# A decoder step on one core: the sample-state step with its outer products in one block, its keys masked one step later, and the prompt state stored by GpSimd

## The chip, the cores and the metric

The kernel is one program on one core of a Trainium2 chip, all in fp32. The metric is the device time of one execution in microseconds. Times in this text come from one profiled execution and from three timed runs of the kernel before.

The engines go by their names in the profile. PE is TensorE, and PEld its weight loads. DVE is VectorE, ACT is ScalarE, POOL is GpSimd and SP is SyncE. Each works through its own instructions in order and waits on semaphores.

## The reference

The reference is one inference step of two layers, on a prompt of 256 tokens and 8 samples of 4 tokens each (288 tokens in all, 1024 features). The part that matters here is retention with 4 heads. For each head and chunk it computes

```
scores = einsum("bhtd,bhsd->bhts", qi, ki) * decay_mask
inner  = einsum("bhts,bhse->bhte", scores, vi)
cross  = einsum("bhtd,bhde->bhte", qi, r) * xi
r_new  = r * chunk_decay + einsum("bhsd,bhse->bhde", ki * zeta, vi)
```

A head has 256 key features and 512 value features, so a state `r` is 256 x 512 a head, 2 MB for the four heads of one sample. Each of the 8 samples brings its own state, which has to be read, used (`cross`), updated with the outer products of its 4 keys and values (`r_new`) and written back. The prompt starts from an empty state and goes through two chunks of 128 tokens. Then come the group norm, gates, the output projections, and a mixture of 32 experts.

## The kernel before, in words

**Weights and states.** Everything large comes through a ring of four slots of 2 MB. SP loads slot after slot in the order in which PE uses them, and reuses a slot when its user is done. A sample's state is such a slot too: DVE updates it in place, ACT stores it from there, and SP waits for that store to land.

**PSUM.** A table gives each PE result ("tile") a bank. In the token part the tiles take banks 0 to 6 in turn, and bank 7 holds the sum over the samples. Ahead of a matmul into a bank PE waits (`wait_free`) until the tile that had the bank before it has been read.

**The retention steps.** Their order is written out in `layer_steps`: four steps `gr` (gate columns) alternate with `st` 0 to 3; then come `r1 0`, `gb 0`, `st 4`, `y 0`; then for the heads 1 to 3 each `kt`, `sc`, `st` 5 to 7, `r1`, `y`; then `ysum`, `gb 1` and the projections. Every engine walks the same list and does its own part of each step.

- `st i` is sample i. PE multiplies the masked queries `qm` with the state (8 matmuls of 32 output rows, four heads side by side in four column groups), and forms the 8 outer products `kzm` x `vrs` of 32 rows (four heads in four row groups), each of 128 x 512 in a bank of its own. DVE adds each to the decayed state in the ring (L1681).
- `kzm` is the key matrix of the samples times a mask that keeps sample i. POOL makes it (L610), in two buffers in turn.
- `r1 h` and `y h` are the first and the second chunk of head h of the prompt. In `y`, tiles `f0` and `f1` carry the last addition to the prompt state, which DVE adds into `r1` (L1674). After that the state is stored.
- POOL also makes the inverse standard deviation of each chunk (`inverse_root`, L576 and L578).

An `st` step has 8 outer products and the banks in turn are 7. So the last outer product of a step has the bank of the first one, and waits until DVE has read it.

Of the kernel before, what the change touches and what calls it, by code (L numbers as in the profile page):

```python
# [304 lines left out]
def build(nc, stream, consts, params, x_in, c_in, gfin, y_out, state_out, state_sample_out, v_out):  # L305
    f32, i32 = mybir.dt.float32, mybir.dt.int32
    ALU, ACT, AX = mybir.AluOpType, mybir.ActivationFunctionType, mybir.AxisListType
    with ExitStack() as ctx:  # L308
# [38 lines left out]
        def C(name):  # L347
            at, width = CONSTS[name]
            return cst[:, at:at + width]
# [173 lines left out]
        def _(sp):  # L523
# [37 lines left out]
            sp.wait_ge(y_stored, 64)  # L561
            sp.wait_ge(rf_stored, 16 * HEADS * DEPTH)


        @block.gpsimd
        def _(pool):
# [13 lines left out]
            for l in range(DEPTH):  # L580
# [11 lines left out]
                for step in STEPS[l]:  # L592
                    kind, i = step
                    if step == ("v", 1):
                        inverse_root(l, 0)
                        inverse_root(l, 1)
                        n_var = 2
                    elif step == ("lnfold", 1):
                        inverse_root(l, n_var)
                        n_var += 1  # L600
                        pool.wait_ge(ln_ready, l * LN_DONE + LN_DONE)
                        pool.dma_start(row(v_out, l), work[:, VV_AT + 2 * D:VV_AT + 2 * D + 2 * P]).then_inc(v_stored, 16)
                        pool.memset(prm[:, ln_at:ln_at + 2 * D], 0.0).then_inc(qm_zero, 1)
                    elif kind == "st":
                        if i == 0:
                            wait_reads(pool, [(l, ("kts", 0), "t")])
                        for b in range(2) if i == 0 else range(i + 1, min(i + 2, NB)):
                            if b >= 2:
                                wait_made(pool, (l, ("st", b - 2), f"1{HEADS - 1}"))
                            pool.tensor_tensor(kzm[:, b % 2, :], kzs[:, :], C("zetas")[:, b:b + 1].broadcast_to([P, DK]), ALU.mult).then_inc(kzm_ready, 1)  # L610
                    elif kind == "r1":
                        inverse_root(l, n_var)
                        n_var += 1
                    elif kind == "y":
                        inverse_root(l, n_var)
                        n_var += 1
                    elif kind == "ysum":
                        inverse_root(l, n_var)
                        n_var += 1
                    elif kind == "o":  # L620
                        for f in range(max(1, 4 * i), min(4 * i + 4, KT - 1)):
                            pool.wait_ge(square_ready, norm_of(l, 2) * KT + f + 1)
                            if f > 1:
                                pool.drain()
                            pool.tensor_tensor(square[2][:, 0, :], square[2][:, 0, :], square[2][:, f, :], ALU.add).then_inc(sum_ready, 1)
# [8 lines left out]
                with pool.If(number > 0):  # L634
                    wait_made(pool, (l, ("pair", 0), f"g{KT // 2 - 1}"))
                    with pool.Fori(0, number) as n:
# [8 lines left out]
                        pool.dma_start(ovd[:, 0:2 * D], halves[bass.ds(l * LAYER_SLOTS + dn, 1), bass.ds(half, 1), :, :].rearrange("s q p w -> (s q p) w")).then_inc(over_down_loaded, 16)  # L645
            pool.wait_ge(v_stored, 16 * DEPTH)
            for r in range(RING):
                if _stores[r]:
                    pool.wait_ge(state_stored[r], 16 * _stores[r])
# [3 lines left out]
        def _(pe):  # L653
# [106 lines left out]
            for l in range(DEPTH):  # L760
                for step in STEPS[l]:
# [103 lines left out]
                    elif kind == "st":  # L865
# [5 lines left out]
                        state = cut(slot(l, step)[:, :], HEADS, 2, DV)  # L871

                        def outer(dt):
                            for h in range(HEADS):
                                wait_free(pe, (l, step, f"{dt}{h}"))
                            for h in range(HEADS):
                                key = (l, step, f"{dt}{h}")
                                made(mm(ps[bank(key)][:, :], kzm[32 * h:32 * h + 32, i % 2, dt * P:dt * P + P],
                                        vrs[32 * h:32 * h + 32, :], True, True), key)

                        for dt in range(2):
                            for h in range(HEADS):
                                last = mm(out[32 * h:32 * h + 32, :], qm[:, i, 2 * h + dt, :], state[:, h, dt, :],
                                          False, i == NB - 1 and dt == 1, skip_group_check=True)
                            if i == NB - 1 and dt == 1:
                                made(last, (l, "ysample"))
                            if dt == 0:
                                pe.wait_ge(kzm_ready, l * NB + i + 1)
                            outer(dt)
                    elif kind == "bts":  # L890
# [162 lines left out]
        def _(act):  # L1053
# [7 lines left out]

            def store_final(l, h):
                wait_reads(act, tiles(l, ("y", h), ("f0", "f1")))
                act.dma_start(row(state_out, l * HEADS + h), r1[:, h % 2, :, :].rearrange("p d e -> p (d e)")).then_inc(rf_stored, 16)

            def square_of(m, f):
# [41 lines left out]
            for l in range(DEPTH):  # L1108
                n_var = 3
                for step in STEPS[l]:  # L1110
# [52 lines left out]
                    elif kind in ("r1", "y"):  # L1163
                        if kind == "r1":
                            if i >= 2:
                                act.wait_ge(rf_stored, l * (16 * HEADS) + 16 * (i - 1))
                            if i >= 1:
                                store_final(l, i - 1)
                            for dt in range(2):
# [8 lines left out]
                    elif kind == "ysum":  # L1178
                        store_final(l, HEADS - 1)
                        store_state(l, NB - 1)  # L1180
# [711 lines left out]
```

## Time and profile before

| | us |
|---|---|
| three timed runs | 1724.3, 1728.74, 1729.92 |
| their median | 1728.74 |
| the profiled execution | 1724.3 |
| its span (first to last instruction) | 1722.7 |
| of which PE is busy | 1675.0 (97%) |
| mean granted TensorE clock | 0.99 |

The span has two layers. Retention's `st` steps run from about 334 to 455 us in the first and from about 1174 to 1296 us in the second; the experts follow in each. A timeline row reads: start, duration, engine, line, operation, output<-inputs, shape, how many instructions are merged in the row, and in brackets how long the engine was idle before it and what ended that. A matmul in fp32 stands in the trace as two records, so four matmuls are "x8". L657 is the helper through which all matmuls go, L1055 that of all ScalarE operations.

### The profile page before, as it was taken

How to read it: one execution, taken by the hardware profiler on the slowest of the kernel's cores; microseconds unless marked ns; L12 is line 12 of the kernel's file. 1: busy time of each engine (PE TensorE's matmuls, PEld its weight loads, DVE VectorE, ACT ScalarE, POOL GpSimd, SP SyncE). 2: the span in 40 equal slices, each digit the busy share in tenths (PEclk: the TensorE clock that was granted, in tenths of full speed). 3: DMA queues.
4: the chain of work that ended last, by engine and by line, in shares of the span. 5: the costliest groups of instructions: out<-in, count | busy, mean ns of one | idle time of the engine just before them, and what ended most of it. 6: DMA issues, size and time to landing. Idle time of an engine off the chain costs nothing. (4 is left out here: it accounts for less than half of the span.)

```text
span 1722.7 us, 20395 instructions
## 1 busy us (share of the span) xinstructions
PE 1675.0 (97%) x8346; PEld 968.2 (56%) x8346; DVE 526.5 (31%) x1265; ACT 258.2 (15%) x502; POOL 46.2 (3%) x93
## 2 busy tenths in 40 slices
PE   6999999999999899999999999999999998999997
PEld 3677764445577554444447777554547765444443
DVE  1220210124611354333442212102263126233346
ACT  3110001101210231111131100010112013211111
POOL 0000000000100000000000000000010010000000
PEclk8999999999999989999999999999999999999999
DMA  9533556467943649999983336443887432899993
GB/s 400 235 138 125 217 201 256 179 245 296 406 188 135 244 148 388 421 421 421 423 345 132 127 120 256 184 147 148 327 347 301 147 134 112 329 422 421 421 421 162
DMA packets 47021, 451.69 MB, mean 262 GB/s; under 512 B 5632, under 2 KB 5888, under 8 KB 7504
## 3 DMA queue, kind: packets, MB, share of 16 engines
q1 hardware_dynamic: 43200, 409.65, 59.6%
q10 hardware_dynamic: 3456, 37.75, 5.2%
q0 software_dynamic: 272, 2.97, 0.4%
q8 instruction: 68, 1.11, 0.2%
q14 instruction: 25, 0.20, 0.0%
HBM read 411.16 MB, written 39.19 MB: 261 GB/s over the span
## 5 line engine op out<-in xcount | busy, mean ns | idle before, releaser
L657 PE MATMUL ps<-ring,work 128*64 128x512 f32 x1536 | 337.9, 595 | 2.9 <-ACT work L1055 2.6
L657 PE MATMUL ps<-ring,hT 128*32 128x128 f32 (+1 forms) x1920 | 319.9, 383 | 2.1 <-DMA ring<-stream 2.0
L657 PE MATMUL ps<-hT,ring 128*128 128x288 f32 x1280 | 314.4, 407 | 1.9 <-DVE work L1608 1.9
L657 PEld LDWEIGHTS ps<-hT,ring 128*128 128x128 f32 x1280 | 242.2, 190 | 71.6 <-issue 6.1
L657 PE MATMUL ps<-work,ring 128*128 128x288 f32 x1024 | 249.6, 406 | 4.1 <-issue 2.3
L657 PEld LDWEIGHTS ps<-ring,hT 128*32 128x32 f32 (+1 forms) x1920 | 154.8, 137 | 168.1 <-issue 163.0
L1055 ACT ACTIVATE work<-ps 128x512 f32<-128x512 f32 (+5 forms) x244 | 109.5, 467 | 837.4 <-PE ps L657 836.5
L657 PEld LDWEIGHTS ps<-ring,work 128*64 128x64 f32 x1536 | 111.7, 137 | 211.3 <-issue 211.0
L657 PEld LDWEIGHTS ps<-work,ring 128*128 128x128 f32 x1024 | 194.2, 190 | 58.7 <-issue 5.4
L657 PE MATMUL ps<-work 128*128 128x288 f32 (+6 forms) x800 | 189.5, 399 | 6.3 <-DVE hT L1751 2.6
L657 PEld LDWEIGHTS ps<-work 128*128 128x128 f32 (+2 forms) x800 | 125.1, 187 | 69.4 <-issue 36.4
L1681 DVE SCALAR_TENSOR_TENSOR ring<-ring,ps 128x512 f32<-128x512 f32 x128 | 78.0, 682 | 162.9 <-PE ps L657 162.9
L1378 DVE TENSOR_TENSOR hT<-hT,ps 128x288 f32<-128x288 f32 x224 | 99.0, 453 | 10.8 <-PE ps L657 7.0
L1721 DVE TENSOR_TENSOR work<-work,ps 128x256 f32<-128x256 f32 x32 | 13.5, 422 | 207.6 <-ACT work L1055 207.6
L657 PE MATMUL ps<-ring,cT 128*32 128x512 f32 x384 | 49.1, 632 | 4.2 <-DMA ring<-stream 4.2
L1055 ACT ACTIVATE modp<-ps 128x512 f32<-128x512 f32 x24 | 14.3, 597 | 240.1 <-PE ps L657 240.1
L1055 ACT ACTIVATE work<-xT 128x288 f32<-128x288 f32 x40 | 16.8, 439 | 191.1 <-DVE xT L1352 191.1
L1055 ACT ACTIVATE work<-work 128x512 f32 (+1 forms) x68 | 37.8, 602 | 29.4 <-issue 26.9
L1700 DVE TENSOR_TENSOR rope<-ps,ovd 128x288 f32<-128x288 f32 x16 | 7.3, 458 | 111.2 <-PE ps L657 111.2
L1625 DVE TENSOR_TENSOR work<-work,ps 128x288 f32<-128x288 f32 x16 | 7.3, 454 | 107.5 <-PE ps L657 107.5
L1633 DVE TENSOR_TENSOR work<-ps,cst 128x288 f32<-128x288 f32 x16 | 7.3, 458 | 104.9 <-PE ps L657 104.9
L1757 DVE COPY work<-ps 128x512 f32<-128x512 f32 x32 | 22.1, 692 | 56.2 <-PE ps L657 56.2
(177 smaller groups left out, 846.8 us busy)
## 6 DMA issues: line engine op xcount, KB each, us to landing
ring<-stream SPq DMA_DIRECT2D x96, 2048.0 KB, 8.6
ring<-stream SPq DMA_DIRECT2D x192, 1024.0 KB, 10.2
state_sample_out<-ring ACTq DMA_DIRECT2D x16, 2048.0 KB, 10.0
state_out<-prm ACTq DMA_DIRECT2D x8, 512.0 KB, 11.4
prm<-params SPq DMA_DIRECT2D x1, 2608.5 KB, 25.8
prm<-params POOLq DMA_DIRECT2D x1, 2608.5 KB, 15.8
cst<-consts SPq DMA_DIRECT2D x1, 1649.0 KB, 19.2
xT<-x_in SPq DMA_DIRECT2D x1, 1152.0 KB, 5.4
```

The lines of the kernel that those rows point to most:

```text
L657: return nc.tensor.matmul(out, lhsT, rhs, start=start, stop=stop, **k)
L1055: return act.activation(out, in_, func, **k)
L1378: taken(dve.tensor_tensor(hT[:, ft, :], hT[:, ft, :], out[:, 0:TOK], ALU.add), key)
L1625: taken(dve.tensor_tensor(at, at, out[:, 0:TOK], ALU.mult), (l, step, f"c{c}"))
L1633: dve.tensor_tensor(y1, x1, C("cos"), ALU.mult)
L1681: taken(dve.scalar_tensor_tensor(state[:, h, dt, :], state[:, h, dt, :], math.exp(decay(h) * NT), out[:, :], ALU.mult, ALU.add), key)
L1700: dve.tensor_tensor(rope[:, f % 2, :], out[:, 0:TOK], sgb[:, f, :], ALU.mult)
L1721: taken(dve.tensor_tensor(hid[:, :, :], hid[:, :, :], up, ALU.mult), (l, pair, "gu"))
L1757: taken(dve.tensor_copy(yslot[:, 512:1024], out[:, :]), (l, pair, "y1"))
```

## The change

Three edits, all in retention.

1. PE, step `st`: before, four state matmuls, the wait for `kzm`, four outer products, four state matmuls, four outer products. Now all eight state matmuls, the wait, and then the eight outer products, the second four behind their own wait for free banks.
2. POOL, step `st`: before, `kzm` of sample i+1 is made in step i (of samples 0 and 1 in step 0). Now `kzm` of sample i is made in step i. What it waits for is the same: the last outer product of sample i-2.
3. The store of the prompt state of a head: before, ACT issues it, ahead of its part of the next `r1` (or in `ysum`). Now POOL issues it in `y`, between its `inverse_root` and whatever its next step has. The wait for all these stores at the end moves from SP to POOL.

```diff
@@ sync
             sp.wait_ge(y_stored, 64)
-            sp.wait_ge(rf_stored, 16 * HEADS * DEPTH)
@@ gpsimd
                     elif kind == "st":
                         if i == 0:
                             wait_reads(pool, [(l, ("kts", 0), "t")])
-                        for b in range(2) if i == 0 else range(i + 1, min(i + 2, NB)):
-                            if b >= 2:
-                                wait_made(pool, (l, ("st", b - 2), f"1{HEADS - 1}"))
-                            pool.tensor_tensor(kzm[:, b % 2, :], kzs[:, :], C("zetas")[:, b:b + 1].broadcast_to([P, DK]), ALU.mult).then_inc(kzm_ready, 1)
+                        if i >= 2:
+                            wait_made(pool, (l, ("st", i - 2), f"1{HEADS - 1}"))
+                        pool.tensor_tensor(kzm[:, i % 2, :], kzs[:, :], C("zetas")[:, i:i + 1].broadcast_to([P, DK]), ALU.mult).then_inc(kzm_ready, 1)
...
                     elif kind == "y":
                         inverse_root(l, n_var)
                         n_var += 1
+                        wait_reads(pool, tiles(l, step, ("f0", "f1")))
+                        pool.dma_start(row(state_out, l * HEADS + i), r1[:, i % 2, :, :].rearrange("p d e -> p (d e)")).then_inc(rf_stored, 16)
...
             pool.wait_ge(v_stored, 16 * DEPTH)
+            pool.wait_ge(rf_stored, 16 * HEADS * DEPTH)
@@ tensor
                         state = cut(slot(l, step)[:, :], HEADS, 2, DV)
-
-                        def outer(dt):
+                        for dt in range(2):
+                            for h in range(HEADS):
+                                last = mm(out[32 * h:32 * h + 32, :], qm[:, i, 2 * h + dt, :], state[:, h, dt, :],
+                                          False, i == NB - 1 and dt == 1, skip_group_check=True)
+                        if i == NB - 1:
+                            made(last, (l, "ysample"))
+                        pe.wait_ge(kzm_ready, l * NB + i + 1)
+                        for dt in range(2):
                             for h in range(HEADS):
                                 wait_free(pe, (l, step, f"{dt}{h}"))
                             for h in range(HEADS):
                                 key = (l, step, f"{dt}{h}")
                                 made(mm(ps[bank(key)][:, :], kzm[32 * h:32 * h + 32, i % 2, dt * P:dt * P + P],
                                         vrs[32 * h:32 * h + 32, :], True, True), key)
-
-                        for dt in range(2):
-                            for h in range(HEADS):
-                                last = mm(out[32 * h:32 * h + 32, :], qm[:, i, 2 * h + dt, :], state[:, h, dt, :],
-                                          False, i == NB - 1 and dt == 1, skip_group_check=True)
-                            if i == NB - 1 and dt == 1:
-                                made(last, (l, "ysample"))
-                            if dt == 0:
-                                pe.wait_ge(kzm_ready, l * NB + i + 1)
-                            outer(dt)
@@ scalar
-            def store_final(l, h):
-                wait_reads(act, tiles(l, ("y", h), ("f0", "f1")))
-                act.dma_start(row(state_out, l * HEADS + h), r1[:, h % 2, :, :].rearrange("p d e -> p (d e)")).then_inc(rf_stored, 16)
...
                             if i >= 2:
                                 act.wait_ge(rf_stored, l * (16 * HEADS) + 16 * (i - 1))
-                            if i >= 1:
-                                store_final(l, i - 1)
...
                     elif kind == "ysum":
-                        store_final(l, HEADS - 1)
```

**PE, step `st 5` of the first layer, before.** `ps7` is the bank of the samples' sum, `ring2` the state's slot, `acc_freeN` says that bank N has been read.

```order
L657 MATMUL ps7<-ring2,prm 32x512 [waits slot_loaded2]
L657 MATMUL ps7<-ring2,prm 32x512 x3
L657 MATMUL ps1<-work,kzm 128x512 [waits acc_free3,acc_free2,acc_free4,acc_free1,kzm_ready]
L657 MATMUL ps2<-work,kzm 128x512
L657 MATMUL ps3<-work,kzm 128x512
L657 MATMUL ps4<-work,kzm 128x512
L657 MATMUL ps7<-ring2,prm 32x512 x4
L657 MATMUL ps5<-work,kzm 128x512 [waits acc_free0,acc_free1,acc_free6,acc_free5]
L657 MATMUL ps6<-work,kzm 128x512
L657 MATMUL ps0<-work,kzm 128x512
L657 MATMUL ps1<-work,kzm 128x512
```

The same step in the changed kernel:

```order
L658 MATMUL ps7<-ring2,prm 32x512 [waits slot_loaded2]
L658 MATMUL ps7<-ring2,prm 32x512 x7
L658 MATMUL ps1<-work,kzm 128x512 [waits acc_free3,acc_free2,acc_free4,acc_free1,kzm_ready]
L658 MATMUL ps2<-work,kzm 128x512
L658 MATMUL ps3<-work,kzm 128x512
L658 MATMUL ps4<-work,kzm 128x512
L658 MATMUL ps5<-work,kzm 128x512 [waits acc_free0,acc_free1,acc_free6,acc_free5]
L658 MATMUL ps6<-work,kzm 128x512
L658 MATMUL ps0<-work,kzm 128x512
L658 MATMUL ps1<-work,kzm 128x512
```

The second block of outer products waits for bank 1, which the first outer product of the same step has filled. Between the two stood four state matmuls; they now stand ahead of the first block.

**POOL, from `r1 0` to `st 6` of the first layer, before.** The pairs of `rstd` rows are `inverse_root`; the `kzm` rows are those of samples 5, 6 and 7.

```order
L576 TENSOR_TENSOR rstd<-moments,cst 128x1 [waits var_ready]
L578 TENSOR_TENSOR rstd<-rstd,cst 128x1
L610 TENSOR_TENSOR kzm<-kzs,cst 128x256 [waits acc_ready1]
L576 TENSOR_TENSOR rstd<-moments,cst 128x1 [waits var_ready]
L578 TENSOR_TENSOR rstd<-rstd,cst 128x1
L610 TENSOR_TENSOR kzm<-kzs,cst 128x256 [waits acc_ready2]
L576 TENSOR_TENSOR rstd<-moments,cst 128x1 [waits b_ready,var_ready]
L578 TENSOR_TENSOR rstd<-rstd,cst 128x1
L576 TENSOR_TENSOR rstd<-moments,cst 128x1 [waits b_ready,var_ready]
L578 TENSOR_TENSOR rstd<-rstd,cst 128x1
L610 TENSOR_TENSOR kzm<-kzs,cst 128x256 [waits acc_ready1]
```

The same place in the changed kernel; the `kzm` rows are those of samples 4, 5 and 6:

```order
L575 TENSOR_TENSOR rstd<-moments,cst 128x1 [waits var_ready]
L577 TENSOR_TENSOR rstd<-rstd,cst 128x1
L608 TENSOR_TENSOR kzm<-kzs,cst 128x256 [waits acc_ready4]
L575 TENSOR_TENSOR rstd<-moments,cst 128x1 [waits var_ready]
L577 TENSOR_TENSOR rstd<-rstd,cst 128x1
L616 DMA state_out<-prm 128x1024 [waits acc_free5,acc_free4]
L608 TENSOR_TENSOR kzm<-kzs,cst 128x256 [waits acc_ready1]
L575 TENSOR_TENSOR rstd<-moments,cst 128x1 [waits b_ready,var_ready]
L577 TENSOR_TENSOR rstd<-rstd,cst 128x1
L575 TENSOR_TENSOR rstd<-moments,cst 128x1 [waits b_ready,var_ready]
L577 TENSOR_TENSOR rstd<-rstd,cst 128x1
L616 DMA state_out<-prm 128x1024 [waits acc_free0,acc_free6]
```

Each `kzm` has moved down by one sample, and those of samples 5, 6 and 7 now stand behind a store that waits for DVE to have read `f0` and `f1` of the head before.

## Rows read from the trace of the kernel before

**Rows 1.** The page: engine, busy us (share of the span), instructions.

```profile
PE 1675.0 (97%) x8346; PEld 968.2 (56%) x8346; DVE 526.5 (31%) x1265; ACT 258.2 (15%) x502; POOL 46.2 (3%) x93
```

**Rows 2.** Windows on PE, both retentions: length, busy (records), clock, DMA share, GB/s.

```profile
332.94:464.00 131.06, 131.06 (x723) 1.00 0.74 301
1173.00:1306.00 133.00, 133.00 (x730) 1.00 0.75 303
```

**Rows 3.** Timeline of PE, step `st 5` and start of `st 6`.

```profile
425.81 1.07 PE L657 MATMUL ps<-ring,prm 128*32 128x512 f32 x8
426.81 1.14 PE L657 MATMUL ps<-work,kzm 32*128 32x512 f32 x8
427.88 1.06 PE L657 MATMUL ps<-ring,prm 128*32 128x512 f32 x8
428.87 1.14 PE L657 MATMUL ps<-work,kzm 32*128 32x512 f32 x8
429.94 1.98 PE L657 MATMUL ps<-work,kz 128*128 128x512 f32 x4
...
438.34 1.06 PE L657 MATMUL ps<-ring,prm 128*32 128x512 f32 x8
```

**Rows 4.** Timeline of DVE, `st 4` to `y 1`.

```profile
418.01 4.87 DVE L1681 SCALAR_TENSOR_TENSOR ring<-ring,ps 128x512 f32<-128x512 f32 x8 [15.32 <-PE ps L657]
423.05 0.70 DVE L1286 BATCH_NORM_STATS2 stats<-ps 128x6 f32<-128x512 f32 x1 [0.16 <-PE ps L657]
...
424.77 1.28 DVE L1674 SCALAR_TENSOR_TENSOR prm<-prm,ps 128x512 f32<-128x512 f32 x2
...
427.96 4.87 DVE L1681 SCALAR_TENSOR_TENSOR ring<-ring,ps 128x512 f32<-128x512 f32 x8 [1.25 <-PE ps L657]
...
435.40 0.70 DVE L1286 BATCH_NORM_STATS2 stats<-ps 128x6 f32<-128x512 f32 x1 [0.59 <-PE ps L657]
...
437.12 1.28 DVE L1674 SCALAR_TENSOR_TENSOR prm<-prm,ps 128x512 f32<-128x512 f32 x2
```

**Rows 5.** The line of the state updates: ns min/median/max, first and last start.

```profile
L1681 DVE SCALAR_TENSOR_TENSOR ring<-ring,ps x128: 679/681/689, 336.2 to 1296.0; 128x512 f32<-128x512 f32 x128
```

**Rows 6.** Timeline of PE, a `mod` step: eight matmuls into four column groups.

```profile
219.25 1.92 PE L657 MATMUL ps<-ring,cT 128*32 128x512 f32 x16
221.10 1.06 PE L657 MATMUL ps<-cst,modp 128*128 128x9 f32 x8
```

**Rows 7.** Timeline, all engines, where PE waits for a bank that DVE reads.

```profile
1697.71 0.18 DVE L1751 TENSOR_TENSOR hT<-hT,ps 128x32 f32<-128x32 f32 x1
...
1697.94 0.30 PEld L657 LDWEIGHTS ps<-work 128*128 128x128 f32 x2 [1.75 <-DVE hT L1751]
1697.94 1.24 PE L657 MATMUL ps<-work 128*128 128x288 f32 x4 [1.29 <-DVE hT L1751]
...
1698.92 0.19 PEld L657 LDWEIGHTS ps<-work 128*128 128x128 f32 x1 [0.19 <-DVE hT L1751]
```

**Rows 8.** Timeline of POOL behind `y 1`, masking keys.

```profile
437.28 0.61 POOL L610 TENSOR_TENSOR kzm<-kzs,cst 128x256 f32<-128x256 f32 x1
```

**Rows 9.** The transfers that POOL issues, by line: ns of the issue.

```profile
L602 POOL DMA_DIRECT2D v_out<-work x2: 638/700/762, 102.7 to 952.1; - x2
L583 POOL DMA_DIRECT2D prm<-params x1: 543/543/543, 874.4 to 874.4; - x1
L631 POOL DMA_DIRECT2D prm<-params x1: 627/627/627, 628.7 to 628.7; - x1
```

**Rows 10.** Timeline of ACT, the store of head 0, and `r1 2`; the store's landing.

```profile
426.13 0.34 ACTq L1064 DMA_DIRECT2D state_out<-prm  x1
...
443.63 0.60 ACT L1055 ACTIVATE prm<-ps 128x512 f32<-128x512 f32 x1 [4.93 <-PE ps L657]
...
DMA to landing us min/median/max: 16.2/16.2/16.2
```

## The prediction, made before the changed kernel ran

> **What bounds the kernel now.** The page's first section shows PE busy for 97% of the span, DVE for 31% and POOL for 3% [rows 1]. A busy PE need not be a fast one, so the next view is the windows on the two stretches that the change touches: PE is busy for 131.06 of 131.06 us and 133.00 of 133.00 us there, at the full clock (1.00, the level of 2.4 GHz) and at a DMA share of 0.74 and 0.75 [rows 2]. Then PE's timeline. The groups of step `st 5` start at 425.81, 426.81, 427.88 and 428.87 us and the step ends at 429.94; none has a bracket for idle time [rows 3]. So PE runs through retention without a wait. What must be seen here: it has nothing to gain from an earlier `kzm` or an earlier store, since it waits for neither. Only two things can change the time: fewer PE microseconds, or a new PE wait. DVE, on the other hand, waits for PE between its batches (1.25 us before the updates of `st 5`) [rows 4].
>
> Nothing behind retention would absorb a PE delay. The weights are loaded as PE frees slots, so the loads move with it.
>
> **Edit 1, PE's order in `st`.** A step costs 429.94 - 425.81 = 4.13 us before: 1.00 for the first four state matmuls, 1.07 for four outer products, and again 0.99 and 1.07 [rows 3].
>
> The second block of outer products must wait until DVE has read the bank of the first outer product of the same step. When is that? The first block starts at 426.81, DVE's first update at 427.96 [rows 3, 4], 1.15 us later; the update takes 0.68 us [rows 5]. So the bank is free at 428.64, and the second block starts at 428.87. The wait exists today, and is met with 0.23 us to spare, because the four state matmuls between the blocks fill the time. That cover is what the edit takes away.
>
> Now the step is made of three pieces.
> - Eight state matmuls in a row. A row with eight matmuls of this shape (128 rows into four column groups of 32, 512 columns) is a `mod` step, which takes 221.10 - 219.25 = 1.85 us [rows 6]. The other end is twice the group of four, 1.00 + 0.99 = 1.99 [rows 3]. I take 1.85, the row with eight.
> - From the start of the first block to the start of the second: 1.15 + 0.68 as above, and the handoff from DVE to PE. Where PE waits for a bank in the last pair of experts, DVE ends at 1697.71 + 0.18 = 1697.89 and PE goes on at 1697.94 [rows 7]: 0.05 us. Sum 1.88. The upper end has a weight load of 0.19 us behind the handoff, as a restart may show it [rows 7]: 2.07.
> - The second block, 1.07.
>
> Sum 1.85 + 1.88 + 1.07 = 4.80 us, against 4.13: 0.67 more per step. The idle in it is 1.88 - 1.07 = 0.81 us, of which 0.14 is given back by the group of eight. There are 8 such steps in each of 2 layers, all with the same seven banks, so 16 x 0.67 = 10.7 us. With 1.99 for the state matmuls it is 2.2 more, with the weight load 3.0 more; below, I see no reason for less than 0.55 per step (8.8 us), which would be a first update 0.12 us sooner.
>
> All other bank waits in these stretches stay met. DVE starts its batch 1.85 + 1.15 = 3.00 us after the step's start instead of 427.96 - 425.81 = 2.15, so 0.85 later, while PE itself is 0.67 later: DVE falls back by 0.18 us only, and at the statistics of `y 1` it waits 0.59 us for PE today [rows 4]. So it catches up there.
>
> **Edit 2, `kzm` one step later.** For samples 0 to 4 nothing that takes long stands ahead of it on POOL. Samples 5, 6 and 7 are made behind the store of the prompt state, so this goes with edit 3.
>
> **Edit 3, the store on POOL.** POOL's order is now: inverse root, wait until `f0` and `f1` are read, issue the store, make `kzm`; PE's outer products stand behind it, then all of PE. Count from the start of the `st` step, S.
> - For `st 6` (and `st 7`): DVE ends `f1` at 437.12 + 1.28 = 438.40 [rows 4] and S is 438.34 [rows 3], so S + 0.06. As DVE waits for PE just before, this offset stays. Handoff 0.05, the issue 0.65 (three kinds of issue on POOL take 0.54 to 0.76 us [rows 9]), `kzm` 0.61 [rows 8], handoff 0.05: ready at S + 1.42.
> - For `st 5`: 424.77 + 1.28 = 426.05 [rows 4] is S + 0.24, and here DVE works without a break from the updates of `st 4` on (0.16 us before the statistics [rows 4]), so the 0.18 us are added: S + 0.42. Ready at S + 1.78.
> - PE asks for it at S + 1.85, as the eight state matmuls now stand ahead. In the old order it would ask at S + 1.00 and stall. So this wait is hidden, by 0.43 us in four steps and by 0.07 us in two. With an issue of 0.76 us the two cost 0.04 us each. I count 0.1 us.
>
> What ACT sheds is worth nothing: it waits 4.93 us for PE before the copies of `r1 2` [rows 10]. The store of head 0 must land before those copies. It was issued at 426.13 and took 16.2 us, to 442.3, and the copy starts at 443.63 [rows 10]; a spare 1.3 us, to which PE's own delay adds. A store from POOL comes 0.05 us after the read, so at about the same place. The final waits cost nothing, since they are met long before the end.
>
> **Sum.** 10.7 + 0.1 = 10.8 us. The profiled execution (1724.3 us, span 1722.7) was the fastest of the three, so on its own time that is 1735.1; on the median of the runs, 1728.74, it is 1739.5. I forecast 1739.5.
>
> The Trainium skill, DMA: Bandwidth & Descriptors, section SWDGE vs HWDGE vs iDMA, says that a transfer issued by GpSimd has its descriptors computed in software by GpSimd's own cores, and its quick table gives about 1 us for it. By that figure, called an estimate here, `kzm` would come at S + 1.77 and S + 2.13, and the two steps `st 5` would cost 0.3 us each, 0.6 in all. The rows of 0.54 to 0.76 us [rows 9] make it 0.1; I keep the rows.
>
> **Rivals.**
>
> *A. The order of PE saves time.* Grouping eight and eight means two changes between the two matmul forms per step instead of four. A group of four state matmuls takes 1.00 us [rows 3] and eight take 1.85 [rows 6], so each change that goes saves about 0.15. If the second block did not have to wait, the step would be 1.85 + 1.07 + 0.86 = 3.78 us (0.86 being a further quartet without a change, from 1.85 - 1.00 = 0.85), 0.35 less than 4.13; 16 steps give -5.6 us, 1723.1. This is the case on the other side. It holds if the bank of the first outer product is free at 1.07 us after the block's start. DVE only begins to read it at 1.15 [rows 3, 4], so the rows speak against it, unless the first result is ready well before the fourth. The point from which it decides is a first update that ends less than 1.42 us after the block's start, against the 1.83 of the rows. 4%.
>
> The Trainium skill, TensorEngine Tiling (Array Packing), section Key Properties, has the rule behind this: changing the tiling mode drains the engine. The trace agrees with the rule, 1.85 for eight against 1.99 for two fours; it does not carry the sum.
>
> *B. POOL's store takes longer than its issue row.* If POOL is held after the issue, say for 1.5 us more (a transfer of 32 KB from POOL has its issue at 0.63 us [rows 9], but none of the three is followed by a `tensor_tensor` in the trace, so the hold is not shown), `kzm` comes at S + 2.92 and S + 3.28. Four steps then stall by 1.07 us and two by 1.43: 7.1 us more, 1746.6. For it: the unknown. Against it: the issue rows. A late landing of the store (over some 19 us) would act at `r1 2`, with the same sign. 14%.
>
> *C. The delay is there but is absorbed,* by slots that land sooner in a stretch where PE waits for transfers, and less than 5 us is left: 1731. Against it: in the retention windows PE never waits [rows 2], and slots are asked for as PE frees them. 9%.
>
> *D. The edit does not do what it says,* as the bank wait is not the binding one: that is A or C in effect, and has no chance of its own.
>
> **How the numbers follow.** The forecast (a bank wait in each of 16 steps, `kzm` hidden) has 73%, A 4%, B 14%, C 9%. Its own range is 8.8 to 10.8 + 2.2 + 3.0 = 16.0 us on runs that lie between 1724.3 and 1729.9: 1733 to 1746. For 8 in 10 I reach up into B, to 1749, and down towards C, to 1731. A measurement tells about 0.3%, 5.2 us, from no change. Slower: the forecast and B, less a little for its low end, 86%. Same: C and that little, 10%. Faster: A, 4%.
>
> **What would show it.** In the timeline of PE: eight state matmuls of some 1.85 us, an outer block, then in every `st` step an idle bracket of about 0.8 us that names DVE's ring update as its end; the step 4.80 us from start to start. In `st 5` to `st 7` no wait that names `kzm`. POOL's `state_out` issues of 0.5 to 0.8 us, each followed at once by `kzm`. Windows over the two stretches about 5.4 us longer each, and nothing different behind them. I am wrong if the second block starts at once (A), if the brackets before the first block name POOL (B), or if retention grows by 5 us per layer and the whole does not (C).

## The result and the profile after

The changed kernel takes 1761.22 us (median of four runs, 1757.57 to 1762.81) against 1729.31 us before (the three runs above and a fourth of 1729.88): a ratio of 1.0184, 95% interval 1.0166 to 1.0203. It is slower, as forecast, but by 31.9 us instead of 10.8, and outside the range, which ended at 1749.

The busy line on the page of the changed kernel, which answers to [rows 1] (its span is 1761.3 us):

```profile
PE 1689.8 (96%) x8346; PEld 979.0 (56%) x8346; DVE 526.7 (30%) x1265; ACT 257.5 (15%) x502; POOL 51.3 (3%) x101
```

PE executes the same number of matmuls and is busy 14.8 us longer. So the loss is not idle time alone: some matmuls took longer. What PE waited for, in all of the execution (total, times, longest):

```profile
PE ps L658 <- ACT work L1052: 20.5, 14, 8.6
PE ps L658 <- DVE ring L1671: 13.6, 16, 0.9
PE ps L658 <- POOL kzm L608: 7.3, 5, 3.5
```

The second row is the forecast wait: 16 times, 0.85 us each, on DVE's update of the first outer product. The third was forecast as nearly nothing, and the first was 16.5 us in 12 waits before. One of its new waits is 2.74 us in the first layer, ahead of the transposes behind `gb 1`; the row of the kernel before is the second one:

```profile
493.77 5.82 PE L658 MATMUL ps<-cst,work 128*128 128x128 f32 x36 [2.74 <-ACT work L1052]
477.49 4.09 PE L657 MATMUL ps<-cst,work 128*128 128x128 f32 x36
```

PE's timeline in the first layer, `st 5`, `st 6` and what follows each (compare [rows 3]). The rows with `kz`, the prompt's keys, form the additions to the prompt state:

```profile
430.66 1.93 PE L658 MATMUL ps<-ring,prm 128*32 128x512 f32 x16
432.85 1.14 PE L658 MATMUL ps<-work,kzm 32*128 32x512 f32 x8 [0.26 <-POOL kzm L608]
434.84 1.14 PE L658 MATMUL ps<-work,kzm 32*128 32x512 f32 x8 [0.85 <-DVE ring L1671]
435.91 1.98 PE L658 MATMUL ps<-work,kz 128*128 128x512 f32 x4
437.73 1.88 PE L658 MATMUL ps<-work,scT 128*128 128x512 f32 x4
...
444.30 1.93 PE L658 MATMUL ps<-ring,prm 128*32 128x512 f32 x16
449.10 1.63 PE L658 MATMUL ps<-work,kzm 32*128 32x512 f32 x8 [2.87 <-POOL kzm L608]
451.56 2.09 PE L658 MATMUL ps<-work,kzm 32*128 32x512 f32 x8 [0.83 <-DVE ring L1671]
453.57 3.39 PE L658 MATMUL ps<-work,kz 128*128 128x512 f32 x4
456.80 1.88 PE L658 MATMUL ps<-work,scT 128*128 128x512 f32 x4
```

Three things can be read here. The bank wait stands in both steps, as in all others. In `st 6` PE is idle for another 2.87 us, and what ends it is `kzm`. And behind that idle time the same matmuls take nearly twice as long: `kz` needs 456.80 - 453.57 = 3.23 us there, and 437.73 - 435.91 = 1.82 us one head earlier. The windows on PE (length, busy, granted clock, DMA share, GB/s) show the clock there:

```profile
434.84:444.30 9.46, 9.46 (x36) 1.00 1.01 428
449.10:456.80 7.70, 6.87 (x20) 0.56 1.00 385
458.52:475.35 16.83, 15.96 (x70) 1.00 0.81 301
```

The granted clock was at its upper level (1.00, 2.4 GHz) before the idle time of 2.87 us, mostly at its lower one behind it (0.56 on average; 0.50 would be 1.2 GHz), and back soon after.

Why is `kzm` late? POOL's timeline, same place (compare [rows 8]):

```profile
431.53 0.62 POOL L616 DMA_DIRECT2D state_out<-prm  x1 [1.64 <-DVE prm L1664]
432.17 0.63 POOL L608 TENSOR_TENSOR kzm<-kzs,cst 128x256 f32<-128x256 f32 x1
440.07 0.19 POOL L575 TENSOR_TENSOR rstd<-moments,cst 128x1 f32<-128x1 f32 x1 [7.28 <-DVE moments L1278]
446.40 0.56 POOL L577 TENSOR_TENSOR rstd<-rstd,cst 128x1 f32<-128x1 f32 x1 [6.14 <-issue]
...
447.77 0.62 POOL L616 DMA_DIRECT2D state_out<-prm  x1
448.42 0.63 POOL L608 TENSOR_TENSOR kzm<-kzs,cst 128x256 f32<-128x256 f32 x1
...
DMA to landing us min/median/max: 14.7/14.7/14.7
```

The store itself takes 0.62 us and `kzm` follows at once, as forecast. The gap is elsewhere: between the two instructions of `inverse_root`, L575 and L577, where the profile has 6.14 us of "issue" and no releaser. What stands there in the code is `pool.drain()`. The store was issued at 431.53 and landed 14.7 us later, at 446.23 (last line, the view of that store alone); L577 starts at 446.40. The next three stores of the layer were issued at 447.77, 463.99 and 478.43 and landed after 14.4, 12.9 and 13.7 us, at 462.17, 476.89 and 492.13; the L577 behind each starts at 462.32, 477.06 and 492.34. The difference is 0.15 to 0.21 us each time, and 0.15 to 0.22 us for the four stores of the second layer, with landings given to 0.1 us. That gave the theory: a drain on POOL also waits until the transfers that POOL issued have landed.

A transfer of another engine does not hold it. In the kernel before, ACT's store of head 0 was in flight from 426.13 to 442.3 us [rows 10], and the two instructions followed each other at once:

```profile
434.03 0.19 POOL L576 TENSOR_TENSOR rstd<-moments,cst 128x1 f32<-128x1 f32 x1 [8.50 <-DVE moments L1288]
434.37 0.55 POOL L578 TENSOR_TENSOR rstd<-rstd,cst 128x1 f32<-128x1 f32 x1
```

### The profile page after: what moved, and what is told of

It reads as the page before. It is cut to its first block and busy times, and to the rows that moved or that the text cites. A ratio compares the mean times of both kernels' runs of the same rounds, so it can differ in the third digit from the quotient of the medians.

```text
span 1761.3 us, 20399 instructions
## 1 busy us (share of the span) xinstructions
PE 1689.8 (96%) x8346; PEld 979.0 (56%) x8346; DVE 526.7 (30%) x1265; ACT 257.5 (15%) x502; POOL 51.3 (3%) x101
## 5 line engine op out<-in xcount | busy, mean ns | idle before, releaser
L658 PE MATMUL ps<-ring,work 128*64 128x512 f32 x1536 | 341.5, 599 | 2.7 <-ACT work L1052 2.7
L1368 DVE TENSOR_TENSOR hT<-hT,ps 128x288 f32<-128x288 f32 x224 | 99.0, 453 | 10.8 <-PE ps L658 7.0
L658 PE MATMUL ps<-work,kzm 32*128 32x512 f32 x256 | 39.4, 685 | 20.9 <-DVE ring L1671 13.6
```

The lines of the kernel that those rows point to most:

```text
L658: return nc.tensor.matmul(out, lhsT, rhs, start=start, stop=stop, **k)
L1368: taken(dve.tensor_tensor(hT[:, ft, :], hT[:, ft, :], out[:, 0:TOK], ALU.add), key)
```

## The experiments

Three theories were on the table. The main one has three terms: the bank wait of edit 1, the drain that holds POOL behind a store (edit 3), and the lower clock behind the long PE wait that follows. R1 says that POOL is held by the work of issuing the store. R2 says that transfers from GpSimd's queue slow the ring's loads. Medians of the timed runs are beside the kernel before from the same batch; the ratio is an estimate from all of these runs, which can differ by about 0.001 from the quotient of the two medians. "ret" below is, in the profiled execution, PE's time from the start of `st 0` to the end of `y 3`. "tail" is the time from there to the first matmul behind the 36 transposes: the matmuls of `gb 1`, then the transposes, the first of which need the samples' rows from ACT. Both are given for the two layers. Before, ret is 129.03 and 129.02, tail 20.55 and 20.55 us.

| kernel | median us | before us | ratio (95%) | ret | tail |
|---|---|---|---|---|---|
| changed | 1761.22 | 1729.31 | 1.0184 (1.0166 to 1.0203) | 141.48, 142.45 | 25.17, 21.71 |
| edit 1 alone | 1737.60 | 1728.29 | 1.0052 (1.0034 to 1.0069) | 135.30, 135.31 | 20.55, 20.54 |
| edit 2 alone | 1726.27 | 1728.38 | 0.9995 (0.9980 to 1.0009) | 129.03, 129.02 | 20.55, 20.55 |
| edit 3 alone | 1754.39 | 1728.29 | 1.0154 (1.0136 to 1.0172) | 134.71, 136.45 | 27.86, 27.39 |
| edits 1, 2 | 1738.31 | 1728.29 | 1.0059 (1.0042 to 1.0076) | 135.31, 135.30 | 20.54, 20.55 |
| edits 1, 3 | 1759.93 | 1727.63 | 1.0194 (1.0172 to 1.0216) | 138.77, 139.09 | 27.46, 27.59 |
| changed, no drain | 1743.03 | 1728.29 | 1.0083 (1.0065 to 1.0101) | 135.82, 135.84 | 20.55, 20.55 |
| changed, two semaphores | 1761.24 | 1727.63 | 1.0190 (1.0166 to 1.0214) | 141.51, 142.26 | 25.65, 22.67 |
| changed, filler (three runs) | 1756.75 | 1728.38 | 1.0178 (1.0151 to 1.0205) | 141.09, 141.48 | 22.24, 25.37 |

**The edits one by one and in pairs.** The edits are those of the diff above. For edit 1 alone:

> The kernel before with edit 1 alone (eight state matmuls, then eight outer products); kzm and the stores as before. Theory (three terms: the bank wait of edit 1; POOL's drain in inverse_root, which holds POOL until the store before it has landed; a lower granted clock behind the long PE wait): only the first term is here, 16 steps x (4.92 - 4.13) = 12.6 us, so about 1742. Every st step takes 4.9 us, with one idle bracket of 0.85 us that names DVE's update; no wait on kzm. Rival R1 (the wait on kzm itself, from POOL's longer list of work, is what costs, and PE's order little): within 5 us of before. Rival R2 (transfers from GpSimd's queue slow the loads): nothing of it here, 1742 as well.

Measured: 9.3 us more (5.9 to 11.9 by the interval), and an `st` step of 4.89 to 4.92 us. Its two rets are 6.27 and 6.29 us longer, 12.6 us together, as expected. The medians show 3 us less than that; where these come back is not shown. Its waits on PE name DVE in the same way (13.6 us in 16 waits), and never `kzm`.

R1, by which edit 1 costs little, expected less than 5 us; it is wrong as to edit 1.

For edit 2 alone:

> The kernel before with edit 2 alone: kzm of sample i is made in step i; PE's order and the stores as before. Theory: without a store ahead of it on POOL, kzm is ready about 0.6 us after inverse_root, and in the old order the first block asks at S + 1.00; in the trace of before kzm of the next sample is ready at S - 0.3 to S - 0.5 in the same place. So hidden: within 0.3% of before. Rival (edit 2 costs by itself in the old order): several us, with PE waits that name kzm.

Measured: no difference, ret to 0.01 us as before. Edit 2 costs nothing by itself.

For edit 3 alone:

> The kernel before with edit 3 alone: POOL stores the prompt state in y, the wait at the end is on POOL; PE's order and the step in which kzm is made are as before. Theory: the two instructions of inverse_root behind a store (L576, then L578 behind the drain) stand apart by what is left of the store's 13 to 15 us; the scaled rows and the transposed keys on ACT come late, and the projections after ysum wait. kzm is made a step ahead and is mostly hidden. By replaying the traces' durations: +12 to +22 us, 1741 to 1751, and no idle bracket for the bank. Rival R1 (only the issue of the store on POOL costs, some 1 us): at most +3 us, since kzm is a step early. Rival R2 (GpSimd's transfers slow the ring's loads): PE waits that name the ring's loads, and a gap of inverse_root that does not end at the landing.

Measured: 26.1 us more, above the 12 to 22 that I expected, and this is the larger part of the loss. It does not simply add to edit 1: 9.3 and 26.1 are more than the 31.9 of the two with edit 2. Why the hold costs less beside edit 1 was not traced. Its timeline of POOL behind the last store of the layer shows the hold at its longest:

```profile
475.69 0.60 POOL L617 DMA_DIRECT2D state_out<-prm  x1
476.31 0.20 POOL L575 TENSOR_TENSOR rstd<-moments,cst 128x1 f32<-128x1 f32 x1
489.40 0.56 POOL L577 TENSOR_TENSOR rstd<-rstd,cst 128x1 f32<-128x1 f32 x1 [12.89 <-issue]
```

The inverse root of the samples (`ysum`) comes 12.89 us late. ACT then scales the samples' rows late, and PE, which had the 15.5 us of `gb 1` as cover, runs out of it. PE's timeline of the same kernel:

```profile
447.84 1.64 PE L659 MATMUL ps<-work,kzm 32*128 32x512 f32 x8 [3.40 <-ACT kz L1056]
...
470.62 15.68 PE L659 MATMUL ps<-hT,ring 128*128 128x288 f32 x64
490.83 6.72 PE L659 MATMUL ps<-cst,work 128*128 128x128 f32 x36 [4.53 <-ACT work L1056]
```

Here `kzm` is made a step ahead and is not what PE waits for; it is `kz` on ACT, which stands behind the rows that wait for the held inverse root. A hold of POOL so reaches PE by whichever way is shortest.

For edits 1 and 2, and for edits 1 and 3:

> Edits 1 and 2 without edit 3: the stores stay on ACT. Theory: kzm is ready about 1.1 us after the step's start and is asked for at 1.85, so it is hidden; the bank wait stays: 1742, as with edit 1 alone, within 2 us. No PE wait names POOL. If making kzm one step later cost by itself, this would be several us above edit 1 alone.

> Edits 1 and 3 without edit 2: kzm is made a step ahead as before, while the drain holds POOL as in the changed kernel. It tells what edit 2 adds. Theory: kzm no longer waits (it is a step early), but the transposed keys kz on ACT, which come behind the held rows, do, as with edit 3 alone (3.4 us there, then half speed). So about the same as the changed kernel: 1757 to 1761. If kzm's place were the main cause of the stall, 1750 or less.

Edits 1 and 2 take 1738.31 us (10.0 us more): that is edit 1 alone within 1 us, though not the 1742 expected. Edits 1 and 3 take 1759.93 us (32.3 us more), as expected. With the `kzm` a step early the loss of the changed kernel is all there, so the place of `kzm` is not its cause.

**The drain taken away.** The edit to the changed kernel:

```diff
-                pool.tensor_tensor(rstd[:, m:m + 1], moments[:, m, 1:2], C("eps"), ALU.add)
-                pool.drain()
+                pool.tensor_tensor(rstd[:, m:m + 1], moments[:, m, 1:2], C("eps"), ALU.add).then_inc(eps_added, 1)
+                pool.wait_ge(eps_added, l * VARS + n + 1)
...
-                        pool.dma_start(...).then_inc(rf_stored, 16)
+                        pool.dma_start(...).then_inc(rf_stored[i % 2], 16)
```

> The changed kernel, all three edits, with inverse_root's drain replaced by a semaphore that its first instruction sets and its second waits for, and the stores' semaphore split in two by buffer (as two stores can now be in flight). Theory: the drain is what holds POOL; without it the second instruction follows the first within 0.5 us although a store is in flight, kzm comes at 1.4 to 1.8 us after the step's start, the wait on it is under 0.4 us, there is no stretch at a low clock, and the time is that of edit 1 alone, 1742 to 1744. Rival R1 (POOL is held by the work of the store itself): the gap stays behind the store, 1755 or more. Rival R2 (the queue slows the loads): the time stays near 1761.

And its control, which has the two semaphores and keeps the drain:

> The changed kernel with the stores' semaphore split in two by buffer and the drain kept: the control for the run without drain. Every theory that blames the drain expects 1761 here, as the changed kernel. If splitting the semaphore were what helped, about 1743.

Measured: 1743.03 without the drain, 1761.24 for the control. The stores are still POOL's and are still in flight, but L578 now follows at once. POOL's timeline of the kernel without the drain:

```profile
433.31 0.62 POOL L617 DMA_DIRECT2D state_out<-prm  x1 [1.72 <-DVE prm L1667]
433.95 0.62 POOL L609 TENSOR_TENSOR kzm<-kzs,cst 128x256 f32<-128x256 f32 x1
441.85 0.19 POOL L576 TENSOR_TENSOR rstd<-moments,cst 128x1 f32<-128x1 f32 x1 [7.28 <-DVE moments L1280]
442.12 0.56 POOL L578 TENSOR_TENSOR rstd<-rstd,cst 128x1 f32<-128x1 f32 x1
```

The tail is back at 20.55 us in both layers, and ret at 135.8. R1 and R2 expected 1755 or more; both fall as explanations of the large part. (Nor does PE wait longer for the ring's loads: 5.6 us in all in the changed kernel, 6.5 before.) One part of the expectation missed: `kzm` was to be ready at 1.4 to 1.8 us after the step's start. In `st 5` it ends at 433.95 + 0.62 = 434.57, 2.14 us after the start at 432.43, and the first outer block begins at 2.20, 1.95 and 1.94 us in `st 5` to `st 7`, where edit 1 alone has 1.86. These late starts are the 1.1 us by which the two rets exceed those of edit 1 alone. The drain accounts for (141.48 + 142.45 + 25.17 + 21.71) - (135.82 + 135.84 + 20.55 + 20.55) = 18.1 us.

**The drain measured by itself.** In the kernel before, one added line behind the issue of a small transfer, 128 KB, in a quiet stretch:

```diff
                         pool.dma_start(row(v_out, l), ...).then_inc(v_stored, 16)
+                        pool.drain()
                         pool.memset(prm[:, ln_at:ln_at + 2 * D], 0.0).then_inc(qm_zero, 1)
```

> The kernel before with one drain added on POOL right behind its issue of v_out (128 KB), ahead of the memset of qm. Theory (a drain on POOL holds until the transfers that POOL issued have landed): the memset, which follows the issue at once in before (102.68 + 0.76 = 103.44), now starts 4 to 5 us after the issue, as that transfer lands in 4.6 to 5.0 us. Rival (the drain waits only for the issuing work of GpSimd, which was long because the queues were full): under 1.5 us after the issue. The time is that of before, since nobody waits for the memset yet.

```profile
101.35 0.76 POOL L602 DMA_DIRECT2D v_out<-work  x1 [1.75 <-DVE work L1298]
106.48 1.80 POOL L604 MEMSET prm<- 128x2048 f32 x1 [4.36 <-issue]
...
954.24 0.64 POOL L602 DMA_DIRECT2D v_out<-work  x1 [1.75 <-DVE work L1298]
958.93 1.80 POOL L604 MEMSET prm<- 128x2048 f32 x1 [4.05 <-issue]
```

The two transfers landed 5.0 and 4.5 us after their issue; the memset starts 5.13 and 4.69 us after it. So the length of the hold follows the landing, at 5 us as at 14. The rival expected under 1.5 us. The one execution took 1728.08 us, about that of before, as nobody waits for the memset.

**The clock.** The edit to the changed kernel, in `st 6` of both layers:

```diff
+                        if i == 6:
+                            fill = wait_free(pe, (l, step, "00"))
+                            for _ in range(12):
+                                mm(fill[:, 0:SEQ], ones[:, :], xT[:, 0, 0:SEQ], True, True)
                         pe.wait_ge(kzm_ready, l * NB + i + 1)
```

> The changed kernel with 12 added matmuls (128x256, into the bank that the next outer product overwrites) ahead of the wait on kzm in step st 6 of both layers; they change nothing that is computed. The drain and its hold of POOL stay. Theory: the added matmuls lie inside the wait of 2.9 and 3.5 us, so they cost nothing; PE is not idle there, the granted clock stays at 1.00 behind it, and the stretch in which outer products and the kz matmuls ran at half speed (about 3 us per layer) is gone: 1761 - 6 = 1755. If the clock had nothing to do with it: 1761 or, if the fillers delay the outer products, more.

```profile
443.81 1.92 PE L658 MATMUL ps<-ring,prm 128*32 128x512 f32 x16
445.66 5.45 PE L658 MATMUL ps<-xT,ones 128*128 128x256 f32 x24
451.04 1.14 PE L658 MATMUL ps<-work,kzm 32*128 32x512 f32 x8
...
454.10 1.98 PE L658 MATMUL ps<-work,kz 128*128 128x512 f32 x4
```

I had sized the fillers at half their length; they take 5.4 us and overrun the wait. The first outer block starts 451.04 - 443.81 = 7.23 us into the step instead of 449.10 - 444.30 = 4.80, 2.43 us later. Ret is nevertheless 0.39 us shorter, and the outer products and `kz` take their usual 1.14 and 1.98 us; the granted clock is 1.00 from 451.04 to 457.64. So the fillers gave back 2.43 + 0.39 = 2.82 us. The stretch at the low clock had cost (2.46 - 1.99) + (2.01 - 1.07) + (3.23 - 1.82) = 2.82 us by the start times of the changed kernel against the usual ones. The second layer agrees: the block starts 1.87 us later and ret is 0.97 us shorter, 2.84 us given back. So with PE kept at work in the wait, the clock stayed up. One of the four runs took 4273 us for a reason that I can't name; the median of the other three, 1756.75, is 4.5 us lower than the changed kernel's, not 6, and the intervals overlap. Most of that difference does not come from the fillers: together the rets are only 1.4 us shorter, and the tails 0.7 us longer. So this experiment rests on its trace.

**The bank.** First, edit 1 with each outer product waiting for its own bank:

```diff
                         for dt in range(2):
                             for h in range(HEADS):
-                                wait_free(pe, (l, step, f"{dt}{h}"))
-                            for h in range(HEADS):
                                 key = (l, step, f"{dt}{h}")
+                                wait_free(pe, key)
```

> Edit 1 alone (kzm and stores as before), but each outer product waits for its own bank only, so that outer products five to seven go on at once and only the eighth waits for DVE's first update. Theory (the bank of the first outer product sets the end of the step): the eighth starts at the same 1.99 us after the first block's start as before, but alone; the step is 0.5 us shorter than with edit 1 alone, 4.4 us, +0.29 x 16 = 4.6 us on before, 1733. The idle bracket that names DVE shrinks to under 0.5 us. Rival (what costs is the change of the order of matmul forms, not the bank): no gain on edit 1 alone, 1738.

Measured: 1735.98 against 1728.38, 1.0053 (1.0033 to 1.0073), ret 134.41 and 134.41: a gain of 0.9 us per layer on edit 1, not 4. The time fits neither side well, and the trace tells why. The weight loads of one step:

```profile
357.88 0.31 PEld L657 LDWEIGHTS ps<-work,kzm 32*128 32x128 f32 x8 [0.84 <-issue]
358.42 0.20 PEld L657 LDWEIGHTS ps<-work,kzm 32*128 32x128 f32 x3 [0.22 <-issue]
...
359.78 0.29 PEld L657 LDWEIGHTS ps<-work,kzm 32*128 32x128 f32 x2 [0.74 <-DVE ring L1677]
360.83 0.30 PEld L657 LDWEIGHTS ps<-ring,hT 128*128 128x128 f32 x2 [0.76 <-issue]
```

The row of eight records is the first four outer products, and the row of two is the eighth. Outer products five to seven did go ahead. The eighth was still released by DVE, 1.90 us after the first, and then took 360.83 - 359.78 = 1.05 us alone, as long as four side by side (1.07). My expectation of 0.5 us less per step had one outer product cost a half of four; it costs the same.

Then the wait was removed for good. Edit 1, and beside it the old order as the control, each with seven outer products per step, so that seven banks suffice:

```diff
     if kind == "st":
-        return [f"{dt}{h}" for dt in range(2) for h in range(HEADS)]
+        return [f"{dt}{h}" for dt in range(2) for h in range(HEADS)][:7]
```

> Edit 1 alone with the eighth outer product of each st step left out, and DVE's update of that quarter-head with it; so the state of head 3, second half, is not updated. Seven banks then hold the seven tiles of a step, and no outer product waits for another of the same step. Theory (bank wait): no idle bracket that names DVE; the step is 1.85 for the states and 1.9 to 2.0 for seven outer products, 3.8 us, against 4.13 in before: 16 x 0.3 = 5 us less than before, 1723. Rival (the order of the forms costs by itself): still above before, 1735 or more.

> The kernel before (old order) with the same eighth outer product left out: the control for the one above. A group of three in four row groups should take nearly what four take (a single one took 1.05 us against 1.07), so the step stays at 4.1 us and the time within 0.1% of before, 1728.

A step of the new order, and then one of the old order:

```profile
355.28 1.90 PE L657 MATMUL ps<-ring,prm 128*32 128x512 f32 x16
357.11 1.99 PE L657 MATMUL ps<-work,kzm 32*128 32x512 f32 x14
359.10 5.39 PE L657 MATMUL ps<-ring,hT 128*128 128x512 f32 x12
```

```profile
354.63 1.04 PE L657 MATMUL ps<-ring,prm 128*32 128x512 f32 x8
355.60 1.14 PE L657 MATMUL ps<-work,kzm 32*128 32x512 f32 x8
356.67 1.06 PE L657 MATMUL ps<-ring,prm 128*32 128x512 f32 x8
357.67 1.13 PE L657 MATMUL ps<-work,kzm 32*128 32x512 f32 x6
358.73 5.85 PE L657 MATMUL ps<-ring,hT 128*128 128x512 f32 x13
```

3.82 us against 4.10. Without the bank wait edit 1 turns from 0.79 us of loss per step into 0.28 of gain: 1717.57 us, 0.9938 (0.9921 to 0.9954), where 1723 was expected, and the control 1725.43, 0.9989 (0.9978 to 0.9999). Their rets (126.74 and 126.57 against 128.98 and 128.97) differ by 4.6 us; the medians differ by 7.9, and the other 3 us I can't place. Neither is a version of the kernel, as both leave an outer product and its update out, but the pair isolates the wait.

## Why the prediction was wrong, point by point

- **What bounds the kernel: right.** PE had no wait in retention, and each new one came out in the time.
- **The bank wait: right in place and cause, a little small in size.** Put at 0.67 us per step, 10.7 in all; edit 1 alone takes up to 0.79 us more per step than before, 12.6 us by its two rets. The states took 1.83 to 1.86 us (1.85 forecast), the second block 1.07. The miss is in the distance between the two blocks: 1.99 us instead of 1.88, in every step. In `st 5` of the changed kernel DVE's first update begins at 434.01 and takes 0.68 us, and PE goes on at 434.84: a handoff of 0.15 us, where I had put the 0.05 of [rows 7] with 0.24 as the upper end.
- **Edit 2 costs nothing: right** (0.9995).
- **Edit 3, and this is the step that failed: what POOL does behind the store.** "POOL's order is now: inverse root, wait, issue the store, make `kzm`" was true of the instructions that read or write data, and I counted them to the end of `kzm`. I did not go on to the next `inverse_root`, where the drain stands. In the kernel before, the drain lay behind no transfer that was in flight: the two inverse roots nearest to one were made before `v_out` was issued. The gap between L576 and L578 was 0.32 us at most in that kernel, and so the drain looked free. With a store of 12 to 15 us in front of it, it holds POOL for the rest of the store's time. In `st 6` of the first layer POOL then issues the next store only at 447.77, and `kzm` is ready at 448.42 + 0.63 = 449.05, 4.75 us after the step's start at 444.30, where the forecast had 1.42. I had put all waits on `kzm` at 0.1 us; the drain costs the 18.1 us above, and the waits that stay without it 1.1 us.
- **Rival B came nearest, for a wrong reason.** It had POOL held by the store for 1.5 us more and 7.1 us on top, at 14%. The hold was real, but the gap that it left was 2 to 13 us, came one inverse root later, and for the first `kzm` behind a store it was none.
- **The wait on `kzm` in `st 5`: nearly.** Forecast as ready at S + 1.78 and asked for at S + 1.85; PE started at 432.85 - 430.66 = 2.19. POOL's issue began at 431.53, while DVE's L1664 had ended at 429.69 + 1.28 = 430.97: 0.56 us of handoff to an issue on POOL where I had put 0.05.
- **The clock was not in the sum at all.** Behind the waits on `kzm` of 2.87 and 3.45 us the matmuls ran at about half speed, which cost 2.82 and 2.83 us. Behind the wait of 2.74 us in the first tail the 36 transposes took 5.82 us; with the filler kernel's wait of 1.47 us there they took 4.15. The trace of the kernel before could have warned me. Its PE waits of 2.51 us (to 585.62) and 1.71 us (to 598.61) are followed by 7 us at a mean granted clock of 0.81 and 0.50, while one of 1.69 us (to 1457.59) is followed by 1.00. So the length of the wait does not decide it alone.
- **The time of an issue.** With the figure of about 1 us that the prediction takes from the Trainium skill, DMA: Bandwidth & Descriptors, the forecast would have been 0.5 us longer. The page's quick table gives that figure as first-byte latency; the issue kept POOL for 0.62 us in the trace, and the choice decided nothing.
- **Rival A** is shown to be a rival in earnest only where the bank wait is gone: 0.28 us of gain per step in the pair with seven outer products, against the 0.35 I gave it. Its point of decision, a first update that ends 1.42 us after the block's start, was wrong: once the second block waits it takes 1.07 us, so a step of 4.13 us leaves 4.13 - 1.85 - 1.07 = 1.21 us from block to block.

The ledger, by start times in both layers. The two rets and the two tails together are 31.7 us longer, against 31.9 between the medians.

| | first layer | second layer |
|---|---|---|
| bank wait, by edit 1 alone | 6.27 | 6.29 |
| first outer blocks of `st 5` to `st 7` later than 1.86 us into the step | 0.33 + 2.94 + 0.07 | 0.36 + 3.51 + 0.44 |
| transposes in the tail start later | 2.90 | 1.10 |
| slower matmuls behind `st 6`'s wait | 2.82 | 2.83 |
| slower transposes | 1.72 | 0.06 |
| sum | 17.05 | 14.59 |
| ret and tail, changed less before | 17.07 | 14.59 |

The two profiled executions differ by 38.6 us; the other 7 lie outside of what the edits touch. 3.7 of them are between the first tail and the second layer's `st 0`, where the kernel before with the one added drain shows 3.5 as well in its profile, so that is a difference between executions.

**Left open.** Without the drain the changed kernel is 4.7 us above edits 1 and 2 by the medians, and the rets explain 1.0 of it (the late starts told above); the intervals (1.0065 to 1.0101 and 1.0042 to 1.0076) overlap, so the other 3.7 may be nothing. What else decides whether the clock falls behind a PE wait stays open too. No version here that does all the work is clearly faster than the kernel before: by the pair with seven outer products, grouping the matmul forms would pay about 0.28 us per step (an estimate), if an eighth bank were free.

## What to carry to other kernels

When an instruction is moved to another engine's queue, walk that queue on to its next barrier, not only to the next instruction that uses data: a drain that costs nothing today may wait for the newcomer. When work between two users of one PSUM bank is moved away, the wait that it covered appears at once; the margin (here 0.23 us) can be read off the timeline beforehand. And price a PE wait of a few microseconds with the slower matmuls behind it, which the waits view does not show.

## What the runs showed of the hardware that I had not expected

- A drain on POOL held until the transfers that POOL itself had issued had landed: ten times measured, L577 or the memset started 0.13 to 0.22 us after the landing, for transfers of 4.5 to 15.3 us. With a store of ACT in flight it did not hold (0.15 us between the two instructions). A semaphore between the two dependent instructions instead let them follow within 0.1 us.
- The granted clock averaged 0.56 in the 7.7 us behind a PE wait of 2.87 us, and matmuls took nearly twice their time; behind the waits of 0.85 us in the `st` steps and of 1.47 us in the filler kernel's tail no such stretch was seen, but behind one of 1.71 us in the kernel before the clock averaged 0.50 for 7 us.
- One outer product of 32 rows took 1.05 us, four side by side in four row groups 1.07.
- An issue on POOL began 0.56 us after the instruction of DVE that released it had ended, where PE started 0.05 us after such an end in the kernel before.
